# Turning norm rows and V on TensorE instead of by transposing DMAs, in an eight-core decoder layer

### What does this kernel compute?

```python
h = modulate(rms_norm(x, norm_ffn1[l]), sh1, sc1)
x = x + 0.5 * gt1[:, None, :] * swiglu(h, ffn1_w_gate[l], ffn1_w_up[l], ffn1_w_down[l])
h = modulate(rms_norm(x, norm_mix[l]), sh2, sc2)
x = x + gt2[:, None, :] * hybrid_mixer(h, w_in[l], q_norm[l], k_norm[l], conv_w[l],
                                       w_attn_branch[l], w_conv_branch[l], w_out[l])
h = modulate(rms_norm(x, norm_ffn2[l]), sh3, sc3)
x = x + 0.5 * gt3[:, None, :] * swiglu(h, ffn2_w_gate[l], ffn2_w_up[l], ffn2_w_down[l])
...
# in hybrid_mixer: 12 heads of 128 in three groups (window, dilation)
DILATED_CONFIGS = ((128, 1), (512, 4), (2048, 16))
o = jnp.einsum('brhnqk,brhnke->brhnqe', p, vc) / denom
```

### What does the change do?

Every later norm is turned on TensorE: four rounds of two column chunks, each 8 (or 6) transposes of 128 x 128 into bank 7, which `hmod` reads out of PSUM in place of the columns in SBUF. The modulation vectors that used bank 7 take turns with it, the down projections of the second SwiGLU mixer use three banks instead of four, and the banks of the convolution's B projection are put in another order. V of the first head and of all heads of groups 1 and 0 is turned in up to four rounds of up to 8 blocks through bank 0, which the projections of V also use. V of the other heads of group 2 is projected with the keys on the partitions and needs no turn. The transposing transfers go. Some waits, the place of two scratch tiles and a mask of cores 0 and 4 follow from this.

```diff
+            holders[buf] = task
             for i in range(n.nt):
...
                 P.put("row", N, i)
-                P.turns(N, i, 2 if n.folded else 1)
...
-            for c in range(KC):
-                P.put("hmod", N, c)
-                if c in (2, 5):
-                    yield 1.0
+            for f in range(4):
+                P.put("trn", N, f, us=2 * n.nt * 0.056)
+                P.put("hmod", N, 2 * f)
+                P.put("hmod", N, 2 * f + 1)
+                if f < 3:
+                    yield 1.6
...
+            seq += [own("v", 3), own("q", 3), own("k", 3)] + [("vt", (a, b, 8), 0) for b in (16, 24, 0, 8)]
+        elif g == 2:
+            seq = [own(kind, tb) for tb in range(4) for kind in "vqk"] + halos
         else:
...
+            vt = lambda b0, n, a=a: ("vt", (a, b0, n), 0)
+            seq = [own(kind, tb) for tb in range(4) for kind in "vqk"]
+            seq += [vt(16, 8), halos[0], vt(24, 8 if g else 7), halos[1], vt(0, NH[g])]
...
+                elif kind == "trn":
+                    N, f = key
+                    nt = norms[N].nt
+                    if f == 0:
+                        pe.wait_ge(S["row"], at["row", N, nt - 1])
+                    before = eighth_before[(kind, *key)]
+                    if before is not None:
+                        pe.wait_ge(S[before[0]], before[1])
+                    for c in (2 * f, 2 * f + 1):
+                        for i in range(nt):
...
+                            t = pe.transpose(out=psb[7][:, (4 * (c % 2) + i) * 128:(4 * (c % 2) + i + 1) * 128], in_=xn, identity=ident[:])
+                    t.then_inc(S["trn"], 1)
...
+                    if what == "v" and direct_v(a):
+                        for j, (b, rows) in enumerate(v_blocks(ix)):
+                            m = 32 if G.x and ix >= 4 else 128
+                            for k in range(KC):
+                                t = mm(pss[0][0:m, j * 128:(j + 1) * 128], rows(k), w[:, k, :], k == 0, k == KC - 1)
...
+                elif kind == "vt":
+                    a, b0, nb = key
+                    pe.wait_ge(S["vcopy"], v_before[(kind, *key)])
...
+                    for b in range(nb):
+                        t = pe.transpose(out=psb[0][:, b * 128:(b + 1) * 128], in_=VT[:, (b0 + b) * 128:(b0 + b + 1) * 128], identity=ident[:])
+                    t.then_inc(S["vt"], 1)
...
-                    ts(out=h[:, c, :], in0=h[:, c, :], scalar1=cols[:, m.acol + c:m.acol + c + 1],
+                    dve.wait_ge(S["trn"], at["trn", N, c // 2])
+                    ts(out=h[:, c, :], in0=psb[7][:, 512 * (c % 2):512 * (c % 2) + 128 * m.nt], scalar1=cols[:, m.acol + c:m.acol + c + 1],
...
+                    dve.wait_ge(S["vt"], n)
+                    dve.tensor_copy(out=Vbs[a % 2][:, b0:b0 + nb, :], in_=psb[0][:, 0:nb * 128].rearrange("p (b i) -> p b i", b=nb)).then_inc(S["vcopy"], 1)
...
-                        sp.dma_start_transpose(out=dst, in_=xn).then_inc(DS[n], 16)
...
-                    sp.dma_start_transpose(out=Vbs[a % 2][:, b0:b0 + nb, :], in_=VT[:, b0 * 128:(b0 + nb) * 128]).then_inc(DS[n], 16)
```

More of the change, by code:

```diff
@@ L83, in put @@
         self.steps.append((kind, key, self.n[kind]))
-        if us and kind not in ("tr0", "trf"):
+        if us and kind not in ("tr0", "trf", "trn"):
             self.last = (kind, self.n[kind])
[L87 to L90, removed]
     def load(self, buf, kind, *key, paced=False):
@@ L173, in conv_order, with direct_v, place_of @@
     return (XTG, 0, 1, 2, 3) if G.x and fc == KC - 1 else range(G.tbs)
+def direct_v(a):
+    return HEADS[a][0] == 2 and a > 0
+def place_of(G, N):
+    run, tg = N
+    if run in ("h1", "o1"):
+        return "b"
+    if run == "h2" or G.x and N == ("o2", 0):
+        return "a"
+    return "c%d" % (tg % 2) if run == "o2" else "f" if tg >= 3 else "f%d" % tg
 def order_of_work(G):
@@ L182, in norm @@
         task = {}
+        buf = place_of(G, N)
         def head():
+            if buf in holders:
+                finish_norm(holders[buf])
+            holders[buf] = task
             for i in range(n.nt):
@@ L508, in order_of_work @@
         halo = lambda kind, x, a=a, g=g: ("halo", (a, kind, 4 + x), HALO_N[g])
-        vturn = lambda b0, n, a=a: ("vturn", (a, b0, n), 0)
+        halos = [halo("v", x) for x in range(G.v_halos[g] if direct_v(a) else HALOS[g])]
+        for x in range(HALOS[g]):
+            halos.insert(min(2 * x + 1, len(halos)), halo("k", x))
         if a == 0:
-            seq = [own(kind, tb) for tb in (0, 1, 2) for kind in "vqk"] + [vturn(16, 12)]
-            seq += [halo(kind, x) for x in range(HALOS[g]) for kind in "vk"] + [vturn(0, NH[g]), ("rest", None, 0)]
-            seq += [own("v", 3), vturn(28, 4), own("q", 3), own("k", 3)]
-        else:
[L515 to L519, removed]
+            seq = [own(kind, tb) for tb in (0, 1, 2) for kind in "vqk"] + halos + [("rest", None, 0)]
+            seq += [own("v", 3), own("q", 3), own("k", 3)] + [("vt", (a, b, 8), 0) for b in (16, 24, 0, 8)]
+        elif g == 2:
+            seq = [own(kind, tb) for tb in range(4) for kind in "vqk"] + halos
+        else:
+            vt = lambda b0, n, a=a: ("vt", (a, b0, n), 0)
+            seq = [own(kind, tb) for tb in range(4) for kind in "vqk"]
+            seq += [vt(16, 8), halos[0], vt(24, 8 if g else 7), halos[1], vt(0, NH[g])]
         if G.x:
@@ L524, in order_of_work @@
                 finish_norm(o2[key[2]])
+            if n == 0 and direct_v(a):
+                P.finish(atts[a - 2])
             if what in ("own", "halo"):
                 proj(key, ncols)
-            elif what == "vturn":
-                P.load("vt%d" % key[1], "vturn", *key)
+            elif what == "vt":
+                P.put("vt", *key, us=key[2] * 0.056)
             else:
@@ L833, in programs, with rr_of @@
         PSs = [Dw[:, 22528 + i * 256:22528 + (i + 1) * 256] for i in range(4)]
+        rr_first = [Dw[:, 20480 + i * 1024:20480 + (i + 1) * 1024].bitcast(F32) for i in range(2)]
+        def rr_of(n):
+            return (rr_first if n <= 4 else rrb)[(n - 1) % 2]
         sqb = [Dw[:, 11264 + i * 512:11264 + (i + 1) * 512] for i in range(2)]
@@ L894, in proj_rhs, with v_blocks @@
             return hq[:, :, k, :, 96:128] if g == 1 else hq[:, :, k, :, 120:128]
+        def v_blocks(ix):
+            if ix < 4:
+                return [(16 + n, lambda k, n=n: hT[:, k, n * OWN_Q:n * OWN_Q + 128]) for n in range(4 * ix, 4 * ix + 4)]
+            if G.x:
+                return [(b, lambda k, b=b: hX[:, k, 32 * b:32 * b + 32]) for b in range(4 * (ix - 4), 4 * (ix - 4) + 4)]
+            return [(4 * (ix - 4) + n, lambda k, n=n: h2h[:, ix - 4, k, 128 * n:128 * n + 128]) for n in range(4)]
         ncols_of = lambda g, ix: PB if ix < 4 else G.halo_n[g]
@@ L1006, in programs @@
             if kind == "projv":
-                m_v += len(kv_parts(VT, HEADS[key[0]][0], key[2]))
-                vcopied[n] = m_v
+                v_before[(kind, *key)] = m_v
+                m_v += 1 if direct_v(key[0]) else len(kv_parts(VT, HEADS[key[0]][0], key[2]))
+                vcopied[n] = end_copied[key[0]] = m_v
+            elif kind == "vt":
+                v_before[(kind, *key)] = m_v
+                m_v += 1
+                end_copied[key[0]] = m_v
             elif kind == "qkput":
@@ L1023, in programs @@
                 N, i = key
-                place = {"h1": "b", "o1": "b", "h2": "a", "o2": "a" if G.x and N[1] == 0 else "c%d" % (N[1] % 2), "f": "f" if N[1] >= 3 else "f%d" % N[1]}[N[0]]
+                place = place_of(G, N)
                 row_before[key] = tiles_seen.get((place, i))
@@ L1027, in programs, with b_bank @@
         late_at = {key: i for i, key in enumerate(late_steps)}
+        def b_bank(n):
+            return (5, 6, 4, 7)[(n - 1) % 4]
         score_before, pv_before = {}, {}
@@ L1049, in programs, with turned_in @@
                 last_on[r % 7] = DRAINED[kind], n
[L1051 to L1055, removed]
+        eighth, eighth_before = None, {}
+        for kind, key, n in P.steps:
+            if kind == "mod" and (key[0] > 2 or key[0] == 2 and key[1] % 2 == 0):
+                eighth_before[(kind, *key)] = eighth
+                eighth = "mcol", n
+            elif kind == "trn":
+                eighth_before[(kind, *key)] = eighth
+                eighth = "hmod", at["hmod", key[0], 2 * key[1] + 1]
+            elif kind == "pv":
+                eighth_before.setdefault("pv", eighth)
+            elif kind == "cb":
+                eighth = "cv", total["cb"]
+        def turned_in(N):
+            return at["trn", N, 3]
         def o_rows(tb):
@@ L1114, in tensor @@
                     t.then_inc(S["trf"], 1)
+                elif kind == "trn":
+                    N, f = key
[7 more added lines that the diff above has]
+                        for i in range(nt):
+                            xn = xn_of(N, i)
```

(166 more changed lines are left out.)

37 lines of the change are left out of this document (19 added, 18 removed).

### What does the profiler show before the change?

One profiled execution on the slowest core, in us unless ns is written; L12 is line 12 of the kernel. 1 busy time (PEld: TensorE's weight loads), 2 busy tenths in 40 slices (PEclk: granted clock), 3 DMA queues, 4 the chain that ended last, 5 costly groups with the idle time before them and its releaser, 6 DMA issues.

```text
span 2236.9 us, 34137 instructions; the slowest of 8 cores (2197.9 to 2236.9 us)
## 1 busy us (share of the span) xinstructions
PE 2145.4 (96%) x11340; PEld 1032.7 (46%) x11340; DVE 1041.5 (47%) x1849; ACT 588.7 (26%) x1039; POOL 497.4 (22%) x607
## 2 busy tenths in 40 slices
PE   1899999999999999999999999899999999999999
PEld 1344444444444444444555555444444544444444
DVE  1254444436644454454545454666433444454443
ACT  2511111123311101136777775211121211111110
POOL 2211210014311122034635645310001212010100
PEclk9999999999999999999999999999999999999999
DMA  9843651208653466087442545741311445052302
GB/s 145 182 60 45 91 80 20 38 14 223 146 76 46 59 95 132 1 185 105 58 51 35 61 48 76 114 51 15 76 38 19 116 69 73 4 74 39 57 36 106
DMA packets 251681, 165.54 MB, mean 74 GB/s; under 512 B 168432, under 2 KB 232048, under 8 KB 249584
## 3 DMA queue, kind: packets, MB, share of 16 engines
q0 software_dynamic: 146832, 127.95, 36.0%
q1 hardware_dynamic: 104672, 35.31, 8.0%
HBM read 207.93 MB, written 19.92 MB: 102 GB/s over the span
## 4 chain that ended last, share of the span: by engine, by line
PE 87%; DMA 4%; issue 2%; DVE 2%; POOL 2%; ACT 1%; SPq 1%; another core or an unknown queue 0%; POOLq 0%; ACTq 0%; DVEq 0%
PE ps L1070 87%; DMA Dw<-ffn_w_gate 2%; DMA B<-B 2%; SPq L2077 1%; ACT C L1438 1%; POOL C L2005 1%; DVE B L1589 0%; DMA C<-C 0%; POOL rstd L2000 0%; SPq L2075 0%; PE ps L1112 0%; DMA B<-C 0%; DVE A L1600 0%; DVE C L1772 0%; ACT Dw L1479 0%
## 5 line engine op out<-in xcount | busy, mean ns | idle before, releaser
L1070 PE MATMUL ps<-B,Dw 128*128 128x512 bf16 (+2 forms) x6144 | 1319.2, 371 | 17.4 <-DMA Dw<-ffn_w_gate 5.6
L1070 PEld LDWEIGHTS ps<-B,Dw 128*128 128x128 bf16 x6144 | 596.5, 98 | 665.7 <-issue 43.3
L1070 PE MATMUL ps<-Dw,E 128*128 128x512 bf16 x1960 | 445.3, 381 | 9.8 <-DVE E L1595 6.3
L1460 ACT ACTIVATE E<-ps 128x512 f32<-128x512 f32 (+1 forms) x264 | 152.7, 578 | 1145.9 <-PE ps L1070 1139.1
L1595 DVE TENSOR_TENSOR E<-ps,E 128x512 bf16<-128x512 f32 (+1 forms) x256 | 171.1, 668 | 601.2 <-PE ps L1070 585.8
L1600 DVE TENSOR_TENSOR A<-ps,A 128x512 f32<-128x512 f32 x552 | 372.7, 689 | 80.7 <-PE ps L1070 79.1
L1070 PEld LDWEIGHTS ps<-Dw,E 128*128 128x128 bf16 x1960 | 188.7, 98 | 251.4 <-issue 36.8
L1913 POOL DMA_DIRECT2D Dw<-ffn_w_gate x60 | 42.5, 708 | 468.6 <-PE ps L1070 468.6
L1070 PE MATMUL ps<-B,C 128*128 128x512 bf16 (+1 forms) x512 | 114.1, 366 | 1.7 <-DVE Dw L1799 1.7
L1625 DVE CAST Dw<-ps 128x480 bf16<-128x480 f32 (+2 forms) x88 | 47.4, 554 | 117.0 <-PE ps L1070 117.0
L1952 POOL DMA_DIRECT2D Dw<-w_in x60 | 54.2, 912 | 161.9 <-PE ps L1070 156.9
(11 more groups left out here) (118 smaller groups left out, 1322.6 us busy)
## 6 DMA issues: line engine op xcount, KB each, us to landing
Dw<-w_in POOLq DMA_DIRECT2D x60, 256.0 KB, 6.5
Dw<-ffn_w_down POOLq DMA_DIRECT2D x58, 256.0 KB, 5.8
Dw<-ffn_w_gate POOLq DMA_DIRECT2D x48, 256.0 KB, 5.0
Dw<-ffn_w_up POOLq DMA_DIRECT2D x48, 256.0 KB, 4.9
C<-w_ada POOLq DMA_DIRECT2D x24, 512.0 KB, 7.5
out<-A SPq DMA_DIRECT2D x15, 512.0 KB, 2.6
A<-xh POOLq DMA_DIRECT2D x3, 2048.0 KB, 48.3
A<-xo POOLq DMA_DIRECT2D x3, 2048.0 KB, 9.7
```

What stands on the lines that cost most here:

```text
L1070: return pe.matmul(out, lhsT=lhsT, rhs=rhs, start=first, stop=final)
L1460: act.activation(out=sgb[b][:, 0:w], in_=pss[b][:, 0:w], func=AF.Silu).then_inc(S["silu"], 1)
```

### How long did it take before?

| | before |
|---|---|
| median of 3 runs | 2240.86 us |
| the profiled execution | 2238.51 us |
| its span, slowest core (core 3) | 2236.9 us |
| spans of cores 0 and 4 | 2202.1 and 2197.9 us |
| TensorE matmul busy | 2145.4 us (96%) |
| VectorE, ScalarE, GpSimd busy | 1041.5, 588.7, 497.4 us |
| queue of the transposing transfers (with the stores), share of 16 DMA engines | 8.0% |
| transposing transfers, issue to landing | 98, medians 2.4 to 4.4 us |

### Did it help?

New time over old: 1.0356, so slower.

| | before | after |
|---|---|---|
| median (4 runs) | 2242.19 us | 2315.85 us |
| ratio, 95% interval | 1 | 1.0356 [1.0284, 1.0428] |
| span of the slowest core in the profile | 2236.9 us (core 3) | 2314.5 us (core 7) |
| TensorE busy | 2145.4 us | 2195.9 us |
| packets of the queue with the transposing transfers | 104672 | 3744 |

The change is slower by 73.7 us.

What follows compares the result with a forecast made beforehand. The prediction took TensorE to bound the kernel: 2241 us plus 40 of work and 25 of waits, less 14 returned, sums to 2292 us. It predicted 2290 us, between 2262 and 2318.

Steps and rivals of the forecast that it cites:

- 27 of turns: Later norms on a full-halo core: 61 row tiles of 8 turns, 488 turns at 0.056 us on TensorE, 27 us.
- 10 of turns: V of the first head and two groups of four heads: 176 turns on TensorE at 0.056 us, 10 us.
- 3 of projections: V of three other heads: 768 matmuls of 128 columns for 192 of 480 or 512, about 43 us for 40.
- 40 us of work on the engine that sets the end: TensorE: 664 turns of norms and V, 37 us, plus 3 us more for V of three heads.
- 20 us at V's bank: Bank shared by turned V and V's projection: waits for copies, 2 us for each of eight heads, 4 for the first.
- Rounds of a norm that is forced through cost some 5 us: Turn rounds of a norm forced through on TensorE: new waits of some 5 us in total.
- About 6 us of lowered clock come back: Beside the idle places around 560 and 1820 us: about 6 us of lowered clock, counted within the 14 us returned.
- 14 us come back: Idle time where turned rows came late, and lowered clock beside it: 14 us counted back, after the new turn's own rounds.
- the two places: TensorE idle where turned rows came late: 3.3 + 2.5 us around 560 us and 4.5 us around 1820 us.

### Why the direction was right and the size was not

The forecast was 2290 us, 49 us more than before; the measured change is 74 us, and the ratio 1.0356 on the 2240.86 us that the forecast started from gives 2320.6 us, above the upper bound of 2318. (The median of 2315.85 us by itself lies just below that bound.)

**The main cause.** TensorE sets the end of this kernel, and the change put on it not only the turns but their place in its one in-order queue. Every round of turns goes through one bank that VectorE has to empty. On core 7 TensorE waited 24.1 us between rounds of norm turns and 20.0 us at the bank that V's turns share with V's projections, 44.1 us that it did not wait before, beside 40 us of new matmuls. With the norms alone put back on transposing transfers the kernel took 2276.1 us: 39.7 of the 73.7 us are theirs, where the forecast's terms for them (27 of turns, 5 of waits, 14 back) come to 18. The other 34.2 us belong to V and the moved banks, where its terms (10 of turns, 3 of projections, 20 of waits) come to 33. With all rounds of a norm ordered one behind the other, and no turn more, two cores took 60 us more (2371.5 for 2311.3, 2370.9 for 2310.8), 36.6 of it the added pauses.

Point by point, on core 7 (2231.3 us before, 2314.5 after):

- "40 us of work on the engine that sets the end": right, in both terms. Eight matmuls of 480 columns in a row take 1.78 us and one alone 0.37, so they start 0.202 us apart; by 1.89 and 0.38 those of 512 start 0.216 us apart, and those of 128 columns 0.056. That gives 664 x 0.056 = 37.2 us for the turns, and for V of three heads 768 x 0.056 = 43.0 us instead of 96 x 0.202 + 96 x 0.216 = 40.1: together 40.1 us. Doubling every turn took 0.059 us a turn in the trace. The Trainium skill states in "TensorE: Matmul & The Clock Gate", section "Wait — 56ns, not 53.3ns?", that matmuls of 128 columns start 55.6 ns apart at full clock; the 0.89 us for 16 turns of the kernel before agree.
- "20 us at V's bank": 20.0 us, right in sum and partly by luck. A copy of 1024 bf16 columns took 0.69 us and not the 1.1 to 1.3 estimated from f32 copies (whose 554 ns was a mean over several shapes; 480 columns alone took 0.66 us), but there were 24 waits of about 0.8 us. Taking them away by another order of the same work gave back only 11.0 us of the total, since attention then waited more and 5 us moved into the next stage.
- "Rounds of a norm that is forced through cost some 5 us": the step that failed. They cost 24.1 us of pauses. 19 of the 64 rounds follow another round with nothing between, because a norm whose row buffer or result is needed next is finished at once; each such round waits 1.25 us for two modulations of 0.5 us and the hand-over. A transfer could wait in the background while TensorE went on; a turn in TensorE's queue cannot.
- "About 6 us of lowered clock come back": the other step that failed. At the end of attention and around the last norms they did: 13.7 us of halved clock before, none after. But the pauses halved the clock elsewhere: in the halo pass 27.3 us instead of 6.8, in the head projections 10.2 instead of none. At half speed that is a loss of at most 18.8 - 10.2 = 8.5 us, since in a part of these stretches TensorE waited anyhow, where 6 were to return.
- "14 us come back": the waits that went sum to nearly that, 44.1 new ones against a rise of idle time of (2314.5 - 2195.87) - (2231.3 - 2144.43) = 31.8 us, so 12.3 us, but not where they were expected: the halo pass, with one of the two places, got worse, and convolution and output gave 11.2 us.

Summed on that core: idle time rose by 44.1 - 12.3 = 31.8 us and busy time by 2195.87 - 2144.43 = 51.4 us, together the 83.2 us measured. Of the busy time 40.1 us are the new matmuls. The other 11.3 us are halved clock and the run-out before a pause, which the forecast left out: with 86 waits of TensorE instead of 49, and 0.22 - 0.056 = 0.16 us of run-out at each, it is about 6 us, which leaves 5 us for the clock. The two terms that were mis-sized, pauses of forced norms (24.1 for 5) and clock (+5 to +8.5 for -6), make 30 to 34 us, and the sum of the forecast, 51 us more, was 32 us short on this core.

Open is the last stage, 5.1 us longer after the change and 5.6 us longer also with the norms back on transfers. On core 7, 2.6 us of that lie behind VectorE's last sum (5.8 us for 3.2), where no engine computes any more, and TensorE's waits for VectorE grew by 0.9 us (2.2 for 1.3); the rest is not accounted for. The stage has three banks for its down projections instead of four, which was not tried alone. Nor was a turn into a bank of which VectorE still reads another part.

The Trainium skill's "VectorE: DVE Perf Modes", section "Rules for kernel authors", advises TensorE for a 128 x 128 transpose where PSUM may be the target, and the DMA crossbar otherwise. Here the measurement decides for the transfer: turning the norms on TensorE cost 39.7 us.

### What carries over to other kernels?

Work that another queue does in the background is not priced by its duration when it moves to the engine that sets the end: add the wait that its place in that engine's order brings, and count how many of its steps follow each other with nothing between. Then look at the clock beside every row of short pauses. A wait taken out at one place is worth only what the next resource does not take back: of 20 us here 11.

### What was not expected of the hardware?

- Pauses of 1.25 us, with 0.61 us of turns between them, came before each of the six falls of the granted clock from 2.4 to 1.2 GHz in the halo pass of core 7, two or three of them each time. Behind such a fall a projection took 3.37 us instead of 1.78. With 48 such pauses instead of 19 the lost clock cost 25 us more, beside 36.6 us of pauses; with twice the turns between the same 19 pauses it cost up to 8.5 us less on one core, and the halved clock was shorter on all six cores with the full halo.
- VectorE copied 1024 bf16 columns out of PSUM in 0.69 us and modulated 512 of them in 0.50 to 0.54 us, where copying 512 f32 columns out of PSUM to bf16 took 0.69 us (L1722).
- 768 matmuls of 128 columns, each with a weight load of its own, started 0.056 us apart, as the turns did.
